# A two-layer streaming encoder on one core: a new order of attention work, shorter stage borders, layers written out

**Profile.** How to read it: one execution, slowest core, us unless ns; L and a number is a source line. 1 busy time by engine, 2 the same in 40 slices (tenths; PEclk the granted TensorE clock), 3 DMA queues, 4 the chain that set the end, 5 groups by cost and what they waited for, 6 DMA issues and landing times. The chain is left out here.

```text
span 3338.2 us, 36695 instructions
## 1 busy us (share of the span) xinstructions
PE 2711.2 (81%) x11666; PEld 1605.0 (48%) x11666; DVE 1602.4 (48%) x3446; ACT 1118.6 (34%) x2862; POOL 460.2 (14%) x955
## 2 busy tenths in 40 slices
PE   3788777787789788999936887777778897999997
PEld 2344444455556544555423444444555564555553
DVE  0376575567684312352113775665676832223421
ACT  3233333444444412211142333343444444221111
POOL 1110121120002112110001101221200021021100
PEclk9899989898899988898958999898988999989999
DMA  6000100010100231112040001000101002311210
GB/s 215 3 7 14 47 8 6 12 52 15 28 28 12 99 128 46 56 55 79 13 160 3 7 15 48 6 6 31 33 15 30 26 13 107 126 54 40 75 59 19
DMA packets 106769, 150.14 MB, mean 45 GB/s; under 512 B 27624, under 2 KB 85864, under 8 KB 104168
## 3 DMA queue, kind: packets, MB, share of 16 engines
q1 hardware_dynamic: 106568, 147.71, 13.4%
HBM read 118.53 MB, written 32.94 MB: 45 GB/s over the span
## 5 line engine op out<-in xcount | busy, mean ns | idle before, releaser
L1002 PE MATMUL pj<-w_buf,xn_t 128*128 128x512 f32 (+5 forms) x2880 | 989.2, 498 | 89.2 <-ACT sq L1251 37.4
L1002 PEld LDWEIGHTS pj<-w_buf,xn_t 128*128 128x128 f32 x2880 | 549.9, 196 | 465.8 <-issue 300.7
L1375 DVE MAX8 top<-acc 128x8 f32<-128x512 f32 (+5 forms) x384 | 343.6, 895 | 13.2
L1378 DVE MATCH_REPLACE8 acc<-top,acc 128x512 f32<-128x512 f32 (+5 forms) x384 | 336.2, 876 | 0.0
L1336 ACT ACTIVATE probs<-probs,nmx 128x640 f32<-128x640 f32 (+7 forms) x256 | 193.9, 757 | 345.1 <-DVE nmx L1505 197.4
L1762 PE MATMUL sc<-xn_t,mi_t 128*128 128x512 f32 x576 | 298.5, 668 | 3.5 <-DVE xi L2090 1.8
L992 PE MATMUL tb<-ident,probs 128*128 128x128 f32 x1104 | 176.8, 284 | 147.5 <-ACT idxs L1324 48.2
L1762 PE MATMUL sc<-w_buf,xn_t 128*128 128x512 f32 x576 | 261.2, 600 | 0.0
L992 PEld LDWEIGHTS tb<-ident,probs 128*128 128x128 f32 x1104 | 124.6, 142 | 209.4 <-issue 133.4
L1161 ACT ACTIVATE z<-pj 128x512 f32<-128x512 f32 (+2 forms) x180 | 74.3, 413 | 424.6 <-PE pj L1002 248.9
L1024 PE MATMUL sc<-kt,qt 64*128 64x512 f32 (+7 forms) x768 | 205.7, 546 | 10.3 <-ACT kt L1161 10.1
(11 more groups left out here) (263 smaller groups left out, 3053.9 us busy)
## 6 DMA issues: line engine op xcount, KB each, us to landing
w_buf<-in_w_in SPq DMA_DIRECT2D x18, 1024.0 KB, 7.6
xt<-out_xs SPq DMA_DIRECT2D x18, 512.0 KB, 3.9
xi<-out_xs SPq DMA_DIRECT2D x18, 512.0 KB, 3.6
out_xs<-xi SPq DMA_DIRECT2D x18, 512.0 KB, 2.9
mix_scratch<-mixt SPq DMA_DIRECT2D x64, 128.0 KB, 1.8
xn_t<-in_w_out SPq DMA_DIRECT2D x2, 4096.0 KB, 14.2
w_buf<-in_w_gate SPq DMA_DIRECT2D x4, 2048.0 KB, 16.4
mi<-mix_scratch SPq DMA_DIRECT2D x16, 512.0 KB, 4.2
```

Source lines behind the costliest of these rows:

```text
L1002: m = nc.tensor.matmul(pj[:, 0:n], xn_t[:, k, t * P:(t + 1) * P], w[:, k, col:col + n], start=k == 0, stop=k == KC - 1)
L1375: link(dve.max(top8[:, :], x))
L1378: link(dve.match_replace(x, top8[:, :], x, TAKEN))
```

**Timings so far.**

- time, median of 3 runs: 3348.89 us (3339.32 to 3349.98)
- the profiled execution's own time, and its span: 3340.07 us, 3338.2 us
- mean granted clock of TensorE: 0.911
- PE busy: 2711.2 us (81%)
- DVE busy: 1602.4 us (48%)
- ACT busy: 1118.6 us (34%)
- POOL busy: 460.2 us (14%)
- first matmul of stage two, layer 0: 73.67 us
- last matmul of layer 0, first transpose of layer 1: ends 1670.2, begins 1695.74 us
- moved by DMA: 150.14 MB

**Task.**

```python
z = split_columns(rms_norm(x, w['g_in']) @ w['w_in'])
# A: band attention with a learned bias, B: latent attention, D: forgetting attention (cumulative decay)
# C: attention over the 256 keys with the highest index score:
logits = jnp.einsum('bqhd,bkd->bqhk', iqb, ik) * IDX_DIM ** -0.5
score = jnp.einsum('bqh,bqhk->bqk', iwb * IDX_HEADS ** -0.5, jax.nn.relu(logits))
top_val, top_idx = lax.top_k(score, k_sel)
...
mix = concat([y_a * silu(a_g), y_b * silu(b_g), y_c * silu(c_g), y_d * silu(d_g)])
x = x + mix @ w['w_out']
x = x + sigmoid(rms_norm(x, w['g_ple']) @ w['w_ple_gate']) * (p @ w['w_ple_proj'])
```

**Change tried.** Stage two: the budgets change, the softmax is split into `sm` (DVE: scores into SBUF, with the row's extreme) and `ex` (ACT: exponential), placed apart, and in B the steps stand in another order. The load of the output weights (`last`) stands behind the last projection in the list; the first half of the gate weights is loaded in stage three. Borders: x is read from the input in layer 0 and not copied first; the loads of stage one stand in another order and have semaphores of their own; DVE evicts half of each transposed tile; the band is masked in stage two; each border clears only a list of semaphores. The loop over the layers is a Python loop, so both layers stand in the program.

```diff
-BEHIND = {A: 14, B: 13, D: 15, C: 15}
+BEHIND = {A: 13, B: 13, D: 11, C: 9}
@@ schedule()
     def project(g, t, i):
         o.append(("proj", g, t, i))
         c, col, n = PIECES[g][i]
+        if (g, t) == PROJECTED[-1] and i == len(PIECES[g]) - 1:
+            o.append(("last",))
...
@@ latent_step(t)
-        softmax(B, t, 0)
-        softmax(B, t, 1)
+        o.extend([("sc", B, t, 0), ("sm", B, t, 0), ("sc", B, t, 1), ("sm", B, t, 1), ("tlat", m),
+                  ("ex", B, t, 0), ("ex", B, t, 1)])
         held_over()
-        o.extend([("tlat", m), ("tp", B, t, 0), ("upq", m)])
-        softmax(B, t, 2)
-        o.extend([("upk", m), ("nsum2", m), ("rstd2", m)])
+        o.extend([("tp", B, t, 0), ("upq", m), ("sc", B, t, 2), ("sm", B, t, 2), ("upk", m), ("nsum2", m),
+                  ("rstd2", m), ("tp", B, t, 1), ("ex", B, t, 2), ("sc", B, t, 3), ("sm", B, t, 3)])
         project(*nx, 0)
-        o.extend([("tp", B, t, 1), ("nmul2", m), ("rope2", m)])
+        o.extend([("nmul2", m), ("rope2", m), ("ex", B, t, 3)])
...
-        softmax(B, t, 3)
@@ the steps of A, D and C
-        if not nx:
-            o.append(("last",))
-        o.extend([("sc", g, t, 0), ("sm", g, t, 0), ("sm", g, t, 1)])
+        o.extend([("sc", g, t, 0), ("sm", g, t, 0), ("ex", g, t, 0), ("sm", g, t, 1), ("ex", g, t, 1)])
...
-        o.extend([("tp", g, t, 1), ("sm", g, t, 3)])
+        o.extend([("tp", g, t, 1), ("ex", g, t, 2), ("sm", g, t, 3), ("ex", g, t, 3)])
@@ tail()
-    main += [("load", 0), ("load_pack", *PACKED[0]), ("load", 1), ("load_gate",), ("load_pack", *PACKED[1]),
+    main += [("load", 0), ("load_pack", *PACKED[0]), ("load_gate", 0), ("load", 1), ("load_gate", 1), ("load_pack", *PACKED[1]),
@@ build()
+        def layer_x(l, t):
+            return (xs[l] if l else ins["x0"])[t]
-                sp.dma_start(xs[0], ins["x0"]).then_inc(s_copy, 16)
...
-        def clear_sems(kept=()):
-            for s in all_sems:
-                if s not in kept:
-                    nc.gpsimd.sem_clear(s)
+        def clear_sems(used=None):
+            for s in used or all_sems:
+                nc.gpsimd.sem_clear(s)
             nc.all_engine_barrier()
...
-        with nc.Fori(0, DEPTH) as layer:
+        for layer in range(DEPTH):
@@ stage one, the loads
+                    load(0)
+                    sp.dma_start(g_in_c[:, :], lay(ins["g_in"], layer)).then_inc(g_loaded, 16)
+                    for t in range(1, XS):
+                        load(t)
+                    load_chunk(sp, layer, 0, w_first)
+                    for t in range(XS, NT):
+                        load(t)
+                    sp.dma_start(gains[:, :, :], ...).then_inc(vec_loaded, 16)
+                    load_chunk(sp, layer, 1, w_second)
+                    sp.dma_start(band, lay(ins["bias_p"], layer)).then_inc(band_loaded, 16)
...
+                    sp.wait_ge(w_first, 2 * 16)
+                    sp.wait_ge(vec_loaded, 6 * 16)
@@ stage one, DVE
-                    dve.wait_ge(vec_loaded, 7 * 16)
...
+                    def second_half(t):
+                        dve.wait_ge(t_full, 2 * t + 2)
+                        for k in range(4, 8):
+                            x = dve.tensor_scalar(xn_t[:, k, t * P:(t + 1) * P], tb[:, 1, (k - 4) * P:(k - 3) * P],
+                                                  g_in_c[:, k:k + 1], None, ALU.mult)
...
-            clear_sems()
+            clear_sems(of_first)
@@ stage two
                         elif st == "last":
...
-                            load_gate(sp, layer, 0)
+                        if (g, t, i) == (A, 0, 1):
+                            pe.wait_ge(w_second, 2 * 16)
-                        elif st == "sm":
+                        elif st == "ex":
...
-            clear_sems(kept=(out_w, ple_w, gate_w[0]))
+            clear_sems(of_second)
@@ stage three
-            clear_sems()
+            clear_sems(of_last)
```

More of the change, by code:

```diff
@@ L229, in gates @@
         turns(g, t)
-    def softmax(g, t, h):
-        o.extend([("sc", g, t, h), ("sm", g, t, h)])
     for i in range(len(PIECES[A])):
@@ L596, in lay @@
             return ap[idx].rearrange(f"a {dims} -> (a {names[0]}) {' '.join(names[1:])}")
+        def layer_x(l, t):
+            return (xs[l] if l else ins["x0"])[t]
         s_load = sem("const_loaded")
-        s_copy = sem("x_copied")
         s_id = sem("ident_built")
@@ L611, in _ @@
                 sp.wait_ge(s_load, 5 * 16)
-                sp.wait_ge(s_copy, 16)
             @block.gpsimd
@@ L656, in build @@
         w_first, rest_loaded = sem("w_first"), sem("rest_loaded")
+        w_second, band_loaded, g_loaded, x_turned = (sem("w_second"), sem("band_loaded"), sem("g_loaded"),
+                                                      sem("x_turned"))
         band_masked, bias_loaded = sem("band_masked"), sem("bias_loaded")
@@ L694, in build @@
         xn_ready = sem("xn_ready")
+        of_first = x_loaded + [x_squared, x_rstd, x_normed, gains_scaled, pool_step, vec_loaded, w_first, g_loaded,
+                               x_turned, t_full, t_free]
+        weights_ahead = [w_second, band_loaded, out_w, ple_w, *gate_w]
+        of_last = mix_in + x_in + p_in + past_loaded + gate_w + [
+            out_w, ple_w, a_full, b_full, c_full, x1_ready, sg_tanh, x2_ready, x2_stored, xn_ready, x_squared, x_rstd,
+            dve_step, pool_step, pj_full, pj_free, t_full, t_free, o_full, o_free, s_full, row_max, probs_ready,
+            probs_scaled, pv_done, idx_full, idx_relu, statsp_in, rstdp_out, past_normed, mixed, q_diag_ready,
+            iq_diag_ready, wsel_ready, ot_ready, bias_loaded]
+        of_second = [w_second, band_loaded] + w_loaded + [
+            s for s in all_sems if s not in (*of_first, *of_last, *weights_ahead, *w_loaded, s_load, s_id)] + [
+            s for s in of_last if s in (t_full, t_free, pool_step, dve_step, pj_full, pj_free, o_free, s_full, row_max,
+                                        probs_ready, pv_done, mixed)]
         order = schedule()
@@ L707, in build @@
                     last_use[next_in_buffer(c)] = pj_use[key]
-        with nc.Fori(0, DEPTH) as layer:
+        for layer in range(DEPTH):
             with ExitStack() as mem, nc.Block() as block:
                 def s1(name, shape, dt=F32):
-                    return mem.enter_context(nc.sbuf_tensor(name, shape, dt))
+                    return mem.enter_context(nc.sbuf_tensor(f"{name}_{layer}", shape, dt))
                 XS = 4
@@ L721, in _, with load @@
                 def _(sp):
-                    for t in range(NT):
+                    def load(t):
                         if t >= XS:
                             sp.wait_ge(x_normed, t - XS + 1)
[L725 to L741, removed]
+                        sp.dma_start(xt[:, t % XS, :], layer_x(layer, t)).then_inc(x_loaded[t % XS], 16)
+                    load(0)
+                    sp.dma_start(g_in_c[:, :], lay(ins["g_in"], layer)).then_inc(g_loaded, 16)
@@ new lines, in _ @@
+                    for t in range(1, XS):
[3 more added lines that the diff above has]
+                        load(t)
+                    sp.dma_start(gains[:, :, :], lay(ins["g_qk"], layer).unsqueeze(0)
+                                 .to_broadcast([P, 8, HD])).then_inc(vec_loaded, 16)
+                    load_chunk(sp, layer, 1, w_second)
+                    sp.dma_start(band, lay(ins["bias_p"], layer)).then_inc(band_loaded, 16)
@@ new lines, in _ @@
+                    for dst, src in ((g_ple_c, "g_ple"), (g_cq_c, "g_cq")):
+                        sp.dma_start(dst[:, :], lay(ins[src], layer)).then_inc(vec_loaded, 16)
+                    sp.dma_start(g_ckv[:, :], ins["g_ckv"][bass.ds(layer, 1), :]
+                                 .to_broadcast([P, CKV])).then_inc(vec_loaded, 16)
+                    sp.dma_start(g_rope[:, :, :], lay(ins["g_rope"], layer).unsqueeze(0)
+                                 .to_broadcast([P, 2, RR])).then_inc(vec_loaded, 16)
@@ L743, in _ @@
+                    sp.dma_start(b_f[:, :], ins["b_f"][bass.ds(layer, 1), :]
+                                 .to_broadcast([P, H])).then_inc(vec_loaded, 16)
+                    sp.wait_ge(w_first, 2 * 16)
+                    sp.wait_ge(vec_loaded, 6 * 16)
                 @block.gpsimd
@@ L759, in _ @@
                         own(x_rstd)
[L761 to L766, removed]
                 @block.scalar
@@ L788, in _ @@
                         if t == 0:
[L789 to L797, removed]
+                            act.wait_ge(g_loaded, 16)
+                        act.wait_ge(t_full, 2 * t + 1)
+                        for k in range(4):
+                            a = act.activation(xn_t[:, k, t * P:(t + 1) * P], tb[:, 0, k * P:(k + 1) * P], ACT.Copy,
+                                               scale=g_in_c[:, k:k + 1])
+                        a.then_inc(t_free, 1)
+                        own(t_free)
                 @block.vector
```

(28 more changed lines are left out.)

**After the run.**

| | before | after |
|---|---|---|
| time, median of 4 runs | 3344.11 us (3329.56 to 3349.98) | 3187.27 us (3182.55 to 3193.89) |
| span of the profiled execution | 3338.2 us | 3180.8 us |
| mean granted clock | 0.911 | 0.917 |
| PE busy | 2711.2 us (81%) | 2683.0 us (84%) |

A forecast was written before the change was run, and what follows sets the result against it. It put the time at the stage borders, where TensorE stands still, and in stage two, where TensorE is some 80% busy and waits for ACT: 3349 - 55 - 26 = 3268 us, range 3222 to 3308.

The forecast's parts named there:

- The borders: Between the stages, where TensorE stands still: 12 + 2 x 11.6 + 2 x 10 = 55 us less.
- the copy: Start of stage one: without copying x, which shares the DMA, it begins near 8 us instead of 20.24, 12 us less.
- the clearing of semaphores: Borders after the three stages: 15, 44 and 48 cleared instead of 89 each, 157 fewer in a layer, 11.6 us.
- the earlier start of the tiles: Stage one: half the evictions go to DVE, first tile waits for one small load; 10 us less in each layer.
- The estimate of 0.074 us for each semaphore cleared: Border into stage two: matmul follows POOL's last memset by 7.1 us, read as clearing 89 semaphores.
- 13 us in each layer, 26 in the sum: Stage two's whole gain, from later exponentials and picks moved into C, allowing for a clock lower than 0.93.
- The 77.8 us in which ACT stood before exponentials: Stage two, per layer: ACT's wait for DVE's row extreme; later exponentials would put PE's copies and squares first.
- the 18.7 us of PE behind ACT's squares: Stage two's projections: PE waits 18.7 us for ACT's squares, which would come first with exponentials later.
- The 86% of DVE from 900 to 1010 us: Stage two: DVE 86% busy with picks, PE 80%; part of the picks moves into C, counted within 13 us a layer.
- The strongest way to the other side: C: picks delay DVE's short steps 5 us each, 16 steps 80 us, exponentials late: 3355 us; no separate chance given.
- a give-back: Stage two: a denser PE may be granted a clock lower than 0.93, reason for counting only 13 us a layer.

**Why the prediction was wrong.**

**The main cause.** Of the 157 us, the new order of the steps of stage two gives 106: with it alone, in the kernel before, the time was 3235.2 us against 3340.9. Nearly all of it is in the latent attention B, whose eight steps took 322.7 us in layer 0 and take 267.4 with the orders alone. The old order had two faults there. ACT took each exponential directly behind its softmax step and stood before it until DVE had the row's extreme (64 us in B of a layer), with the copies and squares that PE needed behind it; with the exponentials moved back in ACT's order alone, B took 295.0 us. And PE met a long projection before the second head's transposes and the fourth head's scores; with that mended and each exponential left directly behind its softmax step, B took 298.5 us.

**The borders: right.** The prediction summed 55 us. The borders alone gave 57.7. Without the copy, stage one begins 13.9 us earlier (forecast 12); stage two's first matmul comes at 44.9 us and not at 73.7, 28.8 us earlier, where the terms for the copy, the clearing of semaphores and the earlier start of the tiles came to 12 + 5.5 + 10 = 27.5. Between layer 0's last matmul and the start of layer 1's stage two (its first load), 67.7 us became 47.5. From stage two's last mark to stage three's first transpose, 13.8 us became 10.0. The estimate of 0.074 us for each semaphore cleared was good enough: from the last work of stage one to the first matmul of stage two, 7.1 us became about 1.9 with 74 fewer to clear, 0.07 us each. The other terms are compared with the traces only; no run has one of them alone.

**Stage two: half of the mechanism seen, its size wrong by nearly four.** The forecast had the exponentials later in ACT's order, so that PE's copies and squares come first, and part of the picks moved into C. The step that failed is "Of all that I count 13 us in each layer, 26 in the sum, since a denser PE may be granted a lower clock than 0.93". Measured were 53 and 44 us, 97 in sum. Three things were missed. The first is which waits the order would end. The 77.8 us in which ACT stood before exponentials, on which the sum leaned, were those behind scores with a bias (L1505), outside B; the 67.0 us behind plain scores (L1500), 64.2 of them in B, stood in the same list and were passed over, and the 18.7 us of PE behind ACT's squares were one of many rows in which PE paid. PE's whole idle time in B was 72 us; the change halves it. The second is PE's own order, for which the sum had no term: scores and transposes ahead of the long projection (and the steps of DVE and ACT that belong to them), without the late exponentials, took 24.2 us off B of layer 0. The third is the clock, whose sign was wrong for B: its granted clock rose from 0.91 to 0.97 as PE's idle time halved. Of the 24.6 us by which PE was busy less in B of layer 0, about 20 are the clock, by the time at the lower level (53.3 us of PE's busy time before, 13.5 after); in layer 1 it is about 11 of 16.1 us. In layer 0 that alone is more than the 13 us that were forecast for all of stage two.

**The budgets: a gain was counted where there is none.** The budgets say how many of C's picks stand behind each mixer. The 86% of DVE from 900 to 1010 us suggested that picks moved out of D would help. Alone they did nothing (3345.6 against 3340.9 us, ratio 1.0009, 0.9992 to 1.0025): A, B and D together gain 23.2 us in layer 0 and C loses 23.6. Whether they help beside the new orders was not run by itself; orders, budgets and borders each alone add up to 158.7 us, and all together gave 156.8, which leaves them little.

**The strongest way to the other side** was that the picks moved into C hold up its short steps by 5 us each and make the exponentials too late for the transposes, which would have given 3355 us. A part of it happened, at 3.5 us a step: DVE has 99.0 us of work in C where it had 47.9, and C takes 27.9 us longer. The path is another than the forecast's: PE waits 2.4 us in C for exponentials at its transposes, before and after, but 20.3 us for the q and k that POOL rotates, where it waited 1.2, and POOL waits 24.7 us for DVE's normalised q and k, where it waited 10.6. C's granted clock fell from 1.00 to 0.91 beside it. Waits in C after, of PE and of POOL:

```profile
PE tb L1010 <- POOL qk L1606: 20.3, 5, 6.4
```

```profile
POOL rt L1572 <- DVE qk L1426: 24.7, 8, 5.3
```

The other mixers gained as much by the moved picks, so the loss did not reach the total.

**What to carry to other kernels.**

In a list that all engines walk in order, look for the engine that stands before one step while others wait for the step behind it: moving only that engine's step back (here the exponential behind the copies that TensorE needs) gave 27.7 us of 322.7 in B. Then look for what TensorE itself does too late in the list: the rest of the new order alone gave 24.2. Measure a theory of load by taking the load away: with 31 of 32 rounds of every pick left out B took 6 us less, with the order changed 55. And where a stage's idle time shrinks, ask for the granted clock of that stage at both ends before a give-back is put into the sum.

**What the runs showed of the hardware.**

TensorE's granted clock went up in B where PE stood less. Over eight kernels with the same kinds of matmuls in B (layer 0): idle 72.0 us and clock 0.91 (before), 70.2 and 0.91 (the borders alone), 67.7 and 0.92 (31 of 32 picks left out), 63.6 and 0.92 (the budgets alone), 54.9 and 0.92 (the rest of the new order alone), 55.8 and 0.94 (late exponentials alone), 36.9 and 0.96 (the orders), 35.6 and 0.97 (after). The sum of the idle time does not settle it: after, PE stood idle 35.6 us in B of layer 0 and 36.1 in layer 1, and was busy 226.1 and 231.2 us. A stretch of lower clock inside B of before (605.60 to 609.01 us) follows 3.5 us in which PE stood still, until 604.25; busy time by stretch, PE alone:

```profile
602.00:604.20 2.20, 0.00 (x0) 1.00 0.06 21
604.20:607.00 2.80, 2.75 (x9) 0.75 0.09 30
607.00:610.00 3.00, 3.00 (x8) 0.67 0.01 3
610.00:613.20 3.20, 0.82 (x3) 1.00 0.00 0
613.20:616.50 3.30, 3.30 (x8) 1.00 0.00 0
```

The mean of 0.67 is a mix of the two levels, 2.4 and 1.2 GHz. The six matmuls of the latents' projection that began at 604.52 us took 2.99 us; in the kernel after they took 2.10 us in six of the eight steps of B. The Trainium skill, "TensorE: Matmul & The Clock Gate", section "What's actually happening", says that the gate throttles TensorE when it idles and that activity releases it. B's rows agree with that: less idle time went with 0.97 and not 0.91. The forecast had assumed the opposite sign, without a row for it.

Not every row goes that way: in stage three of the kernel before, where PE is busy 344 of 360 us, the granted clock was 0.90, and the pause of 2.4 us before 613.18 us was followed by full clock. That about 20 of the 24.6 us in B came from the clock is worked out from the time at each level; that the shorter pauses cause the higher clock is seen over the eight kernels together, but it was not isolated.
